# Third trunk of a decoder step spread over all its gathers, with the sample's scores in another tile

## The chip, the cores and the metric

The kernel runs on one core of a Trainium2 chip. The metric is the device time of one execution in microseconds (us). Three executions of the kernel before took 4216.0, 4216.5 and 4228.5 us, median 4216.5.

## What is computed

Two layers of a decoder for two request groups that share their weights: 512 prompt tokens, and a sample of 8 sequences of 8 tokens. Everything is float32. Cut to what matters:

```python
def layer(x, p):
  h = rmsnorm(x, g_mix); b, c, ha, u, v, ga, gb = split(h @ w_in)       # 1024 x 7168
  o_a = (b * conv3(c * ha)) @ w_a_out
  o_b = (gelu(u) * spatial_gate(layernorm(gelu(v)))) @ w_b_out
  x += (sigmoid(ga) * o_a + sigmoid(gb) * o_b) @ w_mix_o
  x += cross_attention(rmsnorm(x), 256 memory tokens)                   # w_xq, w_xk, w_xv, w_xo
  t = rmsnorm(x, g_ffn); q = t @ w_pq                                   # 8 heads x 2 halves of 128
  s1, i1 = top_k(q1 . sub_keys1, 16); s2, i2 = top_k(q2 . sub_keys2, 16)
  top, pos = top_k(all pairs s1 + s2, 16)                               # 8 heads: 128 experts a token
  x += sum over the 128 experts e of softmax(top) * gelu(t . U[e]) * V[e]   # U, V: 16384 x 1024
```

## The kernel before

**Passes.** The tokens are five tiles of 128 rows. Group 0 holds tiles 0 and 1 (prompt), group 1 holds tiles 2 and 3 (prompt) and tile 4 (the 64 sample rows). There are four passes: p = 0 and 2 are group 0 in layers 0 and 1, p = 1 and 3 are group 1. A pass has a *trunk* (all up to the scores against the sub-keys), then *top-k* (the 16 best of each list, the expert ids and gates), then its *picks*: for each of 128 expert places one gather of 128 rows of U (tile `urow`) and one of V (`vrow`), 0.5 MB each. A 64-row sample tile is folded on 128 partitions and needs 64 picks. So the passes have 256, 320, 256 and 320 picks, 1152 in all.

**Steps.** A step is one pick. GpSimd (POOL) issues in step m the U gather of pick m and the V gather of pick m - 8 (L851, six buffers for each). VectorE (DVE) multiplies U rows with the token's vector and sums (a *dot*, L1458), ScalarE (ACT) makes the weights (L1224, L1226), and V rows are added up with them eight steps later, on DVE (a *sum*, L1474) or on TensorE (PE) by a diagonal matrix (L908). `plan_sums` lists which picks PE sums: in pass 1 the first 72 (they are merged into X on DVE, L1440) and the last 56. In passes 0 to 2 the dots read the token's vector from SBUF (tile T), in pass 3 from PSUM.

**Trunk beside picks.** The trunk of pass p runs beside the picks of pass p - 1. PE, ACT and DVE each run their part of it in a fixed order of jobs, such as ("n", 0, i), the first norm of tile i, transposed and copied out of PSUM; ("v", i); ("c", 0) to ("c", 7) and so on. `phase_jobs` lists the jobs with an owner and a cost, and `places` turns the costs into the step at which each one's result is taken: a stretch of jobs gets a stretch of steps, in proportion to cost. Between jobs an engine does its peer work up to that step (`peer_to`). PE starts a job at the place of the job before it. The third trunk (p = 2) has three stretches: jobs before ("c", 0) over steps 266 to 336, then up to the queries over 336 to 520, then the queries and scores.

**Weights.** SyncE (SP) loads the weights as 136 units of 2 MB into a ring of three buffers (L813); a unit's load is issued when the jobs that read the unit three before it are done on PE. The first three units of the third trunk are v0, v1 and c0.

**Top-k.** That of a pass's tile 0 runs ahead of the pass. Later tiles' top-k (`top_k`) is cut into pieces that DVE does between steps; `topk_window` gives the stretch of steps. For pass 1, which begins at step 256: tile 1 over steps 256 to 310, tile 2 over 310 to 336. Until then their scores lie in `S`: S[0] in RB, S[1] in KV (first half), S[2] (the sample's) in RB[2 DM : 3 DM]. RB also holds F1, into which ACT copies the c jobs, so that ACT waits before ("c", 0) of pass 2 until all top-k of pass 1 is done (L1299). KV[2 DM : 4 DM] holds the transposed sub-keys `skT` while scores are made, and at other times the mixer's gate weights `sgT` and the memory values `vmem`.

Of the kernel before, what the change touches and what calls it, by code (L numbers as in the profile page):

```python
# [23 lines left out]
P = 128  # L24
DM = 1024
# [26 lines left out]
WIDE = 64  # L52
CLOSE = 56
OVER = 3
TILE1 = 54
LATEST = 20
CARRIED = (-50, -41, -32, -23, -14, -5, 14, 38)
CARRY = 54
# [43 lines left out]
def topk_window(p, i):  # L102

    if p == 2 * DEPTH - 1:
        return step_base(p) + (CARRY + 2 if i == 1 else NSEL * (i - 1) + OVER), step_base(p) + NSEL * i - (8 if i == 1 else LATEST)
    if p % 2:
        return step_base(p) + (0, TILE1)[i - 1], step_base(p) + (TILE1, 2 * HEAD)[i - 1]
    if p:
        return step_base(p) + OVER, step_base(p) + NSEL - LATEST
    return step_base(p) + FIRST, step_base(p) + FIRST + WIDE  # L110
# [21 lines left out]
def phase_jobs(g):  # L132

    nt = len(GROUPS[g])
    fm, last = 8 * ncols(g) * 4 / 2290, 7.1

    def tm(i, n):
        return last if i else 13.7 * n - last * (n - 1)

    def block(kind, a, owner):  # L140
        return [((kind, BLK * a + i), owner, 1, fm) for i in range(BLK)]

    jobs = [(("par",), "act", 1, 0.2)]
    if g:
        jobs += [(("st",), "act", 1, 1)]
    jobs += [(("sw",), "dve", 2, 1)]
    if g:
        jobs += [(("sw64",), "dve", 1, 1)]
    jobs += [(("n", 0, i), "dve", 2, 2 if i else 14) for i in range(nt)]
    jobs += [(("v", i), "act", 2, tm(i, nt)) for i in range(nt)]  # L150
    for a in range(2):
        jobs += block("c", a, "act")
        if a == 0:
            jobs += [(("lg",), "dve", 2, 1), (("lb",), "dve", 2, 2 * nt)]
        jobs += block("h", a, "dve") + block("b", a, "dve") + block("u", a, "act")
    if g:
        jobs += [(("zo",), "act", 2, 1)]
    jobs += [(("mx", c), "dve", 1, 2.5) for c in range(KC)]
    for a in range(2):
        jobs += block("ga", a, "act") + block("oa", a, "dve") + block("gb", a, "act") + block("ob", a, "dve")  # L160
    jobs += [(("mo", i), "dve", 2, tm(i, nt)) for i in range(nt)]
    if not g:
        jobs += [(("mt", m), "dve", 2, 1) for m in range(MC)]
        jobs += [(("k", m), "act", 2, tm(m, MC)) for m in range(MC)]
        jobs += [(("vv", m), "act", 2, tm(m, MC)) for m in range(MC)]
    jobs += [(("kt", m), "act", 2, 1) for m in range(MC)]
    jobs += [(("n", 1, i), "dve", 2, 2 if i or g else 14) for i in range(nt)]
# [12 lines left out]
    if g:  # L180
        jobs += [(("os", b), "act" if b == NSEQ - 1 else "none", 2, 3.5) for b in range(NSEQ)]
        jobs += [(("ot",), "act", 1, 3)]
    jobs += [(("fg",), "row", 2, 2)]
    jobs += [(("xo", i), "dve", 2, tm(i, nt)) for i in range(nt)]
    norms = [(("n", 2, i), "act", 2, 2) for i in range(nt)]
    jobs += norms[:-1] + [(("sk", 0), "act", 2, 2), (("sk", 1), "act", 2, 2)] + norms[-1:]
    for h in range(PH):
        jobs += [(("pq", c), "act", 1, fm) for c in queries_before(h)]
        jobs += [(("sc", h), "act", 2, 2)]
    return jobs  # L190
# [20 lines left out]
def places(p):  # L211

    mine = phase_jobs(p % 2)
    late = [k for k, j in enumerate(mine) if j[0] == ("pq", 0)][0]
    early = [k for k, j in enumerate(mine) if j[0] == ("c", 0)][0]
    if p == 0:
        score = {("sc", h): (0, 0, 3, 8, 13, 18, 24, 29)[h] for h in range(PH)}
        at, out = 0, []
# [162 lines left out]
def decoder_step(nc, A, O):  # L381
# [17 lines left out]
    with ExitStack() as ctx:  # L399
# [71 lines left out]
        spent = m16[:, :, :].rearrange("p (h i) n -> p h i n", i=2)  # L471
        sel = spent[:, :, 1, :]
        part_of = m16[:, :, :].bitcast(U16).rearrange("p (h i) n -> p h i n", i=2)[:, :, 0, :].rearrange("p h (j n) -> p h j n", j=2)
        S = [RB[:, 0:2 * DM], KV[:, 0:2 * DM], RB[:, 2 * DM:3 * DM]]
        XN = RV[:, :].rearrange("p (t d) -> p t d", t=3)
        VT = XN
        XN_APART = RB[:, 2 * DM:5 * DM].rearrange("p (t d) -> p t d", t=3)
        mT_of = [RV[:, 0:KC * ncols(g)].rearrange("p (c n) -> p c n", c=KC) for g in range(2)]
        PT = RV[:, 0:8 * GC].rearrange("p (i n) -> p i n", i=8)
        probs_of = [[RB[:, F + DM:F + 2 * DM], RB[:, F:F + DM]], [RV[:, 2 * DM:3 * DM], RB[:, F:F + DM]]]  # L480
        sgT = KV[:, 2 * DM:3 * DM].rearrange("p (g t) -> p g t", g=KC)
        sgT64 = KV[0:NS, 3 * DM:3 * DM + 8 * NS].rearrange("p (g t) -> p g t", g=KC)

        kT = KV[:, 0:2 * DM].rearrange("p (c n) -> p c n", c=KC)
# [385 lines left out]
        def _(pe):  # L870
# [97 lines left out]
            def trunk(p):  # L968
# [40 lines left out]
                for c in range(KC):  # L1009
                    begin((p, "mx", c))  # L1010
                    out = pf((p, "mx", c))
                    pick_row = ident[0:KC, c:c + 1].to_broadcast([KC, P])
                    pe.matmul(out[:, 0:GC], pick_row, SGB.unsqueeze(1).to_broadcast([KC, 2, P]), start=True, stop=False)
                    for i in range(2):
                        m = pe.matmul(out[:, i * P:(i + 1) * P], VT[:, i, c * P:(c + 1) * P], sgT[:, c, :], start=False, stop=(i == 1))
                    if g:
                        pe.matmul(out[:, GC:GC + NS], pick_row, SGB[:, 0:NDEC].unsqueeze(1).to_broadcast([KC, NSEQ, NDEC]),
                                  start=True, stop=False)
                        m = pe.matmul(out[:, GC:GC + NS], VT[0:NS, 2, c * P:(c + 1) * P], sgT64[:, c, :], start=False, stop=True)
                    end(m)  # L1020
# [134 lines left out]
        def _(act):  # L1155
# [106 lines left out]
            def trunk(p):  # L1262
# [35 lines left out]
                act.activation(std[:, 0:nt], bna[:, 0:nt, 1], ACT.Sqrt, bias=eps[:, :]).then_inc(ln_std, 1)  # L1298
                n = ncols(g)  # L1299
                if p:  # L1300
                    act.wait_ge(idx_done, turns_to(p - 1, len(GROUPS[(p - 1) % 2]) - 1 if g == 0 else 0))
                for a in range(2):
                    for c in range(BLK * a, BLK * a + BLK):
                        evac((p, "c", c), F1[:, c, 0:n], pf((p, "c", c)))
# [25 lines left out]
                if not g:  # L1330
                    for m in range(MC):
                        evac((p, "k", m), ktok[:, m, :], pt((p, "k", m)))
                    for m in range(MC):
                        evac((p, "vv", m), vmem[:, m, :], pt((p, "vv", m)))
                if p:
# [81 lines left out]
        def _(dve):  # L1417
# [292 lines left out]
            def trunk(p):  # L1710
# [42 lines left out]
                        rep = dve.tensor_copy(s64[:, c], sgw8[:, c, :].unsqueeze(1).to_broadcast([NS, NSEQ, NDEC]))  # L1753
                    rep.then_inc(sg8_rep, 1)
                take((p, "sw"))
                done(dve.tensor_tensor(sgT, chunks(pt((p, "sw"))), tri[:, :].unsqueeze(1).to_broadcast([P, KC, P]), ALU.mult))
                if g:
                    take((p, "sw64"))
                    done(dve.tensor_tensor(sgT64, chunks(ps[0:NS, BANK[p, "sw64"], :]),
# [213 lines left out]
```

## Time and profile before

| | before |
|---|---|
| median of three runs | 4216.5 us |
| profiled execution | 4221.2 us |
| its span | 4219.5 us |
| busy: PE, DVE, POOL, ACT | 81%, 71%, 62%, 23% |
| moved by DMA | 1518.7 MB, mean 360 GB/s |
| mean granted TensorE clock | 0.91 |

The profiled execution took 4.7 us more than the median. A *stretch* below is a part of the span, in us from its start. The U gathers are issued in order, so that the number of them in a stretch gives the steps it holds. By that count pass 0 has steps 0 to 255 (up to 1414.5 us) and step 256 begins at 1414.5 us; 1493 us is step 284, 1617 us step 325, 1650 us step 337 and 1890 us step 409.

### The profile page before, as it was taken

What the parts mean: (1) busy time and instruction counts of PE and PEld (TensorE: products, weight loads), DVE (VectorE), ACT (ScalarE), POOL (GpSimd) and SP (SyncE); (2) the same over time, 40 slices, a digit from 0 to 9 for tenths busy, and PEclk for the clock granted to TensorE, in tenths of its full rate; (3) what the DMA queues carried; (4) which work ended last, traced back from release to release, by engine and by line L of the source; (5) the groups of instructions that cost most, each with busy time, mean ns of one, the idle gap of its engine ahead of it and who ended that gap; (6) DMA issues with size and microseconds to landing.
All of it is one profiled execution on the core that took longest, in us unless ns stands there. A gap on an engine that the chain in (4) does not pass through costs nothing. (4 is left out here: it accounts for less than half of the span.)

```text
span 4219.5 us, 36666 instructions
## 1 busy us (share of the span) xinstructions
PE 3406.9 (81%) x11120; PEld 2028.9 (48%) x11120; DVE 2976.8 (71%) x5923; ACT 950.3 (23%) x2768; POOL 2620.0 (62%) x2318
## 2 busy tenths in 40 slices
PE   9999989999899678877656959897888866765655
PEld 6875645675645224765344625664545422222211
DVE  2110488987677867887878688997868777676776
ACT  1001231122322322012213321121313222221221
POOL 0000275676667677776767676776756777777775
PEclk9999999999999999978878989899989999989877
DMA  5344598999999999999999989999999999999998
GB/s 190 137 145 174 207 366 332 402 383 374 386 390 399 346 351 387 402 404 406 409 400 401 403 314 373 403 399 407 364 404 389 363 409 409 397 410 409 409 410 333
DMA packets 461419, 1518.69 MB, mean 360 GB/s; under 512 B 41124, under 2 KB 45540, under 8 KB 461224
## 3 DMA queue, kind: packets, MB, share of 16 engines
q0 software_dynamic: 331776, 1208.11, 73.5%
q1 hardware_dynamic: 129448, 308.25, 19.5%
q8 instruction: 90, 1.47, 0.1%
q14 instruction: 105, 0.86, 0.1%
HBM read 1508.97 MB, written 7.23 MB: 359 GB/s over the span
## 5 line engine op out<-in xcount | busy, mean ns | idle before, releaser
L851 POOL DMA_INDIRECT urow<-in_peer_u_dram,idx x1152 | 1349.7, 1172 | 1133.7 <-DVE idx L1583 481.8
L851 POOL DMA_INDIRECT vrow<-in_peer_v_dram,idx x1152 | 1268.1, 1101 | 446.0 <-issue 313.9
L908 PE MATMUL ps<-vrow,diag 128*128 128x512 f32 x1900 | 1009.0, 666 | 438.3 <-DMA vrow<-in_peer_v_dram,idx 393.7
L933 PE MATMUL ps<-RH,W 128*128 128x256 f32 (+1 forms) x4608 | 1173.5, 416 | 94.5 <-DVE RH L1740 42.5
L1458 DVE CUSTOM_DVE_ANT_0 urow<-urow,T 128x1024 f32<-128x1024 f32 x768 | 938.2, 1223 | 265.3 <-DMA urow<-in_peer_u_dram,idx 242.0
L933 PEld LDWEIGHTS ps<-RH,W 128*128 128x128 f32 x4608 | 898.1, 196 | 371.9 <-DVE RH L1740 43.5
L908 PEld LDWEIGHTS ps<-vrow,diag 128*128 128x128 f32 x1900 | 362.2, 206 | 1039.4 <-issue 866.7
L1474 DVE SCALAR_TENSOR_TENSOR X<-vrow,wts,X 128x1024 f32<-128x1024 f32 x598 | 769.3, 1286 | 129.1 <-issue 111.7
L1458 DVE CUSTOM_DVE_ANT_0 urow<-urow,ps 128x1024 f32<-128x1024 f32 x320 | 389.2, 1219 | 220.5 <-DMA urow<-in_peer_u_dram,idx 216.3
L1224 ACT ACTIVATE gel<-dots 128x4 f32<-128x4 f32 x288 | 59.1, 205 | 1997.1 <-DVE dots L1458 1955.8
L933 PE MATMUL ps<-RB,W 128*128 128x256 f32 (+1 forms) x1024 | 259.0, 414 | 12.3 <-DVE RV L1842 7.1
L952 PE MATMUL ps<-W,RB 128*128 128x512 f32 (+1 forms) x576 | 258.2, 609 | 5.0 <-DVE RB L1863 4.7
L1226 ACT ACTIVATE wts<-gel,gate 128x1 f32<-128x1 f32 x1152 | 245.1, 283 | 9.3
L933 PEld LDWEIGHTS ps<-RB,W 128*128 128x128 f32 x1024 | 199.1, 195 | 69.5 <-DVE RV L1842 7.9
L1239 ACT ACTIVATE diag<-ident,wts 128x128 f32<-128x128 f32 x475 | 167.9, 391 | 127.5 <-PE ps L908 126.5
L952 PE MATMUL ps<-W,RV 128*128 128x512 f32 (+1 forms) x320 | 142.8, 606 | 60.6 <-DVE RV L1848 60.6
L952 PEld LDWEIGHTS ps<-W,RB 128*128 128x128 f32 (+1 forms) x576 | 107.8, 189 | 151.6 <-issue 144.9
L952 PE MATMUL ps<-W,RH 128*128 128x512 f32 (+1 forms) x320 | 144.1, 604 | 19.4 <-DVE RH L1740 19.4
L952 PEld LDWEIGHTS ps<-W,RV 128*128 128x128 f32 (+1 forms) x320 | 58.0, 184 | 143.7 <-issue 81.3
L1260 ACT ACTIVATE RB<-ps 128x256 f32<-128x256 f32 (+3 forms) x134 | 52.7, 418 | 299.2 <-PE ps L933 245.8
L1224 ACT ACT_TABLE_LOAD x74 | 94.9, 1283 | 80.4 <-issue 63.4
L952 PEld LDWEIGHTS ps<-W,RH 128*128 128x128 f32 (+1 forms) x320 | 57.8, 183 | 101.8 <-issue 81.1
(246 smaller groups left out, 2325.1 us busy)
## 6 DMA issues: line engine op xcount, KB each, us to landing
W<-in_w_in_dram SPq DMA_DIRECT2D x56, 2048.0 KB, 18.9
W<-in_w_pq_dram SPq DMA_DIRECT2D x16, 2048.0 KB, 18.8
urow<-in_peer_u_dram,idx POOLq DMA_INDIRECT x1152, 11.4
vrow<-in_peer_v_dram,idx POOLq DMA_INDIRECT x1152, 11.5
W<-in_w_a_out_dram SPq DMA_DIRECT2D x8, 2048.0 KB, 19.1
W<-in_w_b_out_dram SPq DMA_DIRECT2D x8, 2048.0 KB, 19.0
W<-in_w_mix_o_dram SPq DMA_DIRECT2D x8, 2048.0 KB, 14.1
W<-in_w_xq_dram SPq DMA_DIRECT2D x8, 2048.0 KB, 16.1
```

The costliest lines, as they stand in the source:

```text
L851: return pool.indirect_dma_start(ring[:, slot, :], None, table, bass.IndirectOffsetOnAxis(ap=idx[:, q % TSLOT, e:e + 1], axis=0))
L908: o = pe.matmul(ps[:, bank + b, :], diag[:, pe_turn[m] % NDIAG, :], vrow[:, m % NV, b * 512:(b + 1) * 512], start=m in pe_first, stop=m in ...
L933: m = pe.matmul(pf(name), slot(u)[:, k, c % BLK * P:c % BLK * P + P], src[:, k, 0:ncols(name[0] % 2)], start=(k == 0), stop=(k == KC - 1))
L952: m = pe.matmul(ps[0:rows, BANK[p, kind, i] + a, :], src[:, k, i * P:i * P + rows], row_slot((p, kind, n))[:, k % 4, a * 512:(a + 1) * 512 ...
L1224: ch.link(act.activation(gel[:, :], dots[:, at, :], ACT.Gelu_apprx_tanh))
L1226: w = act.activation(wts[:, at, j:j + 1], gel[:, j:j + 1], ACT.Copy, scale=gate[:, q % TSLOT, e + j:e + j + 1])
L1239: act.activation(diag[:, pe_turn[m] % NDIAG, :], ident[:, :], ACT.Copy, scale=wts[:, m // GRP % WRING, m % GRP:m % GRP + 1]).then_inc(diag ...
L1260: act.activation(out, in_, func).then_inc(act_evac, 1)
L1458: dve.tensor_tensor_reduce(urow[:, m % NU, :], urow[:, m % NU, :], rows, 1.0, 0.0, ALU.mult, ALU.add, dots[:, n % WRING, m % GRP:m % GRP + ...
L1474: dve.scalar_tensor_tensor(out=out, in0=vrow[:, m % NV, :], scalar=wts[:, m // GRP % WRING, m % GRP:m % GRP + 1], in1=base, op0=ALU.mult, ...
```

## The change

Four edits:

- **Top-k windows of pass 1.** TILE1 is 104 instead of 54 and the end of the last window is TILE2 = 152 instead of 80: tile 1 over steps 256 to 360, tile 2 over 360 to 408.
- **Places.** The third trunk has one stretch from step 266 to 520 for all jobs before the queries. The first norm's copies cost 3 and 1.3 instead of 14 and 2, in every trunk. In steps: ("n", 0, 1) of pass 2 moves from 293 to 269, ("v", 0) from 325 to 280, ("c", 0) from 337 to 286, ("h", 0) from 346 to 296, ("ob", 7) from 442 to 419, ("vv", 0) from 474 to 461; the queries and scores stay. In passes 1 and 3 the copies and v move 2 to 4 steps ahead: ("n", 0, 0) from 44 to 42 and from 591 to 588, ("v", 0) from 53 to 49 and from 601 to 597. The PSUM banks of many jobs are other ones.
- **Scores.** S[2] lies in KV[2 DM : 3 DM], over the half of `skT` that a head's score no longer needs when it is copied there. `sgT` of group 0 lies in KV[3 DM : 4 DM].
- **Waits.** ACT waits before ("c", 0) for the top-k of tile 0 alone, and in pass 2 for that of the sample tile before it copies the memory values ("vv").

```diff
-TILE1 = 54
+TILE1 = 104
+TILE2 = 152
...
-        return step_base(p) + (0, TILE1)[i - 1], step_base(p) + (TILE1, 2 * HEAD)[i - 1]
+        return step_base(p) + (0, TILE1)[i - 1], step_base(p) + (TILE1, TILE2)[i - 1]
...
-    jobs += [(("n", 0, i), "dve", 2, 2 if i else 14) for i in range(nt)]
+    jobs += [(("n", 0, i), "dve", 2, 1.3 if i else 3) for i in range(nt)]
...
-    if p % 2:
-        stretches = [(0, late, begin, end - CLOSE)]
-    else:
-        stretches = [(0, early, begin, step_base(p - 1) + 2 * HEAD), (early, late, step_base(p - 1) + 2 * HEAD, end - CLOSE)]
+    stretches = [(0, late, begin, end - CLOSE)]
...
-        S = [RB[:, 0:2 * DM], KV[:, 0:2 * DM], RB[:, 2 * DM:3 * DM]]
+        S = [RB[:, 0:2 * DM], KV[:, 0:2 * DM], KV[:, 2 * DM:3 * DM]]
...
-        sgT = KV[:, 2 * DM:3 * DM].rearrange("p (g t) -> p g t", g=KC)
+        sgT_of = [KV[:, (3 - g) * DM:(4 - g) * DM].rearrange("p (g t) -> p g t", g=KC) for g in range(2)]
...
-                    act.wait_ge(idx_done, turns_to(p - 1, len(GROUPS[(p - 1) % 2]) - 1 if g == 0 else 0))
+                    act.wait_ge(idx_done, turns_to(p - 1, 0))
...
+                    if p:
+                        act.wait_ge(idx_done, turns_to(p - 1, len(GROUPS[1]) - 1))
                     for m in range(MC):
                         evac((p, "vv", m), vmem[:, m, :], pt((p, "vv", m)))
```

In the orders below, a number such as L952 is a line of the kernel it is from; in the changed kernel the same line stands one to three lines higher. On PE, at the start of the third trunk, before: L922 are transposes (RV: the first norm), L952 the v projection, and two L908 are the sum of one pick.

```order
L922 MATMUL ps<-ident,PAR 128x48
L908 MATMUL ps<-vrow,diag 128x512 x16
L922 MATMUL ps<-ident,TMP 128x128 x8
L908 MATMUL ps<-vrow,diag 128x512 x4
L922 MATMUL ps<-ident,RV 128x128 x8
L908 MATMUL ps<-vrow,diag 128x512 x44
L922 MATMUL ps<-ident,RV 128x128 x8
L908 MATMUL ps<-vrow,diag 128x512 x6
L952 MATMUL ps<-W,RH 128x512 x2
```

The same place in the changed kernel (L919, L949, L905), and behind it the first c jobs (L930):

```order
L919 MATMUL ps<-ident,PAR 128x48
L905 MATMUL ps<-vrow,diag 128x512 x16
L919 MATMUL ps<-ident,TMP 128x128 x8
L905 MATMUL ps<-vrow,diag 128x512 x2
L919 MATMUL ps<-ident,RV 128x128 x8
L905 MATMUL ps<-vrow,diag 128x512 x2
L919 MATMUL ps<-ident,RV 128x128 x8
L905 MATMUL ps<-vrow,diag 128x512 x2
L949 MATMUL ps<-W,RH 128x512 x4
...
L949 MATMUL ps<-W,RH 128x512 x10
L905 MATMUL ps<-vrow,diag 128x512 x10
L930 MATMUL ps<-RH,W 128x256 x8
```

The second transpose stood behind 22 sums of the first and stands behind one now; the c jobs stand among sums, where before they stood behind all 72 of them.

On DVE, where the first norm of the third trunk is copied out of PSUM (L1740), before, amid the second half of tile 1's top-k (`tops` and `pos` are its last selection):

```order
L1611 MAX_INDEX pos<-tops,KV 128x8 x8
L1458 ISA urow,dots<-urow,T 128x1024
L1458 ISA dots 128x1
L1740 TENSOR_TENSOR RH<-ps,PARC 128x8x128
```

And in the changed kernel (L1739), where tile 1's top-k has just begun:

```order
L1755 TENSOR_TENSOR KV<-ps,tri 128x1024
L1457 ISA urow,dots<-urow,T 128x1024
L1457 ISA dots 128x1
L1610 MAX_INDEX i<-m,KV 128x8 x8
L1739 TENSOR_TENSOR RH<-ps,PARC 128x8x128
```

The copy moved ahead past most of the pieces of that top-k.

On DVE further on in the changed kernel, at about step 375: L1457 is a dot, L1473 a sum, L1611 a piece of the sample tile's top-k, L1841 a product of the mixer.

```order
L1611 MATCH_REPLACE KV<-m,KV 128x128 x8
L1457 ISA urow,dots<-urow,T 128x1024
L1457 ISA dots 128x1
L1473 SCALAR_TENSOR_TENSOR X<-vrow,wts,X 128x1024
L1841 TENSOR_TENSOR RV<-ps,RV 128x256
```

Before, all top-k pieces of pass 1 stood ahead of step 336, where nearly every sum was PE's; now some of them stand among sums on DVE.

## Rows read from the trace of the kernel before

**Rows 1.** The page: GB/s moved in 40 equal slices of the span

```profile
GB/s 190 137 145 174 207 366 332 402 383 374 386 390 399 346 351 387 402 404 406 409 400 401 403 314 373 403 399 407 364 404 389 363 409 409 397 410 409 409 410 333
```

**Rows 2.** Stretches: their length, and columns as the first line names them

```profile
core 0: us, PE busy (x) PEld busy (x) DVE busy (x) ACT busy (x) POOL busy (x), PEclk, DMA share, GB/s
1493.00:1617.00 124.00, 97.82 (x218) 37.83 (x219) 88.28 (x265) 27.49 (x94) 99.06 (x82) 1.00 0.95 347
1650.00:1890.00 240.00, 198.31 (x820) 160.23 (x820) 200.63 (x286) 34.15 (x119) 176.87 (x144) 0.88 1.03 404
1890.00:2400.00 510.00, 361.31 (x1221) 238.72 (x1220) 393.83 (x607) 130.84 (x356) 348.49 (x306) 0.85 1.03 404
2340.00:2420.00 80.00, 80.00 (x283) 50.84 (x282) 59.98 (x216) 27.29 (x88) 57.30 (x53) 1.00 1.02 406
600.00:900.00 300.00, 294.20 (x1020) 188.77 (x1020) 270.39 (x601) 58.30 (x157) 197.53 (x162) 0.94 0.96 362
2600.00:2800.00 200.00, 188.44 (x665) 131.09 (x664) 190.78 (x414) 30.92 (x96) 135.65 (x112) 0.90 1.03 401
```

**Rows 3.** U gathers on POOL in stretches: busy us (number), clock, DMA share, GB/s

```profile
1414.50:1493.00 78.50, 30.83 (x28) 0.93 0.97 359
1493.00:1617.00 124.00, 46.21 (x41) 1.00 0.95 347
1617.00:1650.00 33.00, 11.65 (x12) 0.95 1.02 392
1650.00:1890.00 240.00, 91.17 (x72) 0.88 1.03 404
```

**Rows 4.** SP's queue in order of time: start, us, what, count

```profile
1309.22 71.47 SPq L813 DMA_DIRECT2D W<-in_w_in_dram  x3
...
1627.06 1.05 SPq L813 DMA_DIRECT2D W<-in_w_in_dram  x2
```

**Rows 5.** POOL's groups: two of 1415 to 1615 us, one of 3400 to 3600

```profile
L851 POOL DMA_INDIRECT vrow<-in_peer_v_dram,idx x67 | 82.3, 1228 | 20.4 <-issue 15.6 <-PE ps L908 4.9
L851 POOL DMA_INDIRECT urow<-in_peer_u_dram,idx x68 | 77.0, 1133 | 20.7 <-issue 20.7
...
L851 POOL DMA_INDIRECT urow<-in_peer_u_dram,idx x78 | 75.8, 972 | 23.8 <-issue 22.6 <-DVE dots L1458 1.2
```

**Rows 6.** The page: the gathers' DMA queue; issues of a weight unit

```profile
q0 software_dynamic: 331776, 1208.11, 73.5%
...
W<-in_w_in_dram SPq DMA_DIRECT2D x56, 2048.0 KB, 18.9
```

**Rows 7.** PE's groups on lines L908 and L952, 1493 to 1650 us

```profile
L908 PE MATMUL ps<-vrow,diag 128*128 128x512 f32 x204 | 98.5, 612 | 31.8 <-DMA vrow<-in_peer_v_dram,idx 27.0 <-ACT diag L1239 4.7
L952 PE MATMUL ps<-W,RH 128*128 128x512 f32 x64 | 29.4, 592 | 0.0
```

**Rows 8.** PE in order of time: start, us; sums beside a projection

```profile
2341.14 3.62 PE L933 MATMUL ps<-RH,W 128*128 128x256 f32 x16
2344.59 5.31 PE L908 MATMUL ps<-vrow,diag 128*128 128x512 f32 x12
2349.74 0.59 PE L933 MATMUL ps<-RH,W 128*128 128x256 f32 x2
```

**Rows 9.** DVE on tile KV, 1414.5 to 1650 us: busy us (instructions)

```profile
1414.50:1650.00 235.50, 40.82 (x202) 0.97 0.97 357
```

**Rows 10.** DVE's groups of the short convolution, 1660 to 1900 us

```profile
L1814 DVE SCALAR_TENSOR_TENSOR RB<-TMP,PARC,RB 128x256 f32<-128x256 f32 x16 | 7.8, 485 | 0.6
...
L1811 DVE TENSOR_SCALAR RB<-TMP,PARC 128x256 f32<-128x256 f32 x8 | 3.7, 458 | 0.0
```

**Rows 11.** Start of the fourth trunk, in order of time: a copy, a gather

```profile
2517.36 1.20 DVE L1740 TENSOR_TENSOR RH<-ps,PARC 128x1024 f32<-128x1024 f32 x1
...
2505.36 10.79 POOL L851 DMA_INDIRECT vrow<-in_peer_v_dram,idx  x1 [0.30 <-issue]
```

**Rows 12.** Waits (us, times, longest): of 1493 to 1617 us, of 600 to 760

```profile
PEld ps L908 <- ACT diag L1239: 23.3, 15, 3.2
...
DVE bns L1768 <- ACT RV L1296: 13.5, 3, 11.7
```

More of the change, by code:

```diff
@@ L214, in places @@
     late = [k for k, j in enumerate(mine) if j[0] == ("pq", 0)][0]
-    early = [k for k, j in enumerate(mine) if j[0] == ("c", 0)][0]
     if p == 0:
@@ L1014, in trunk @@
                     for i in range(2):
-                        m = pe.matmul(out[:, i * P:(i + 1) * P], VT[:, i, c * P:(c + 1) * P], sgT[:, c, :], start=False, stop=(i == 1))
+                        m = pe.matmul(out[:, i * P:(i + 1) * P], VT[:, i, c * P:(c + 1) * P], sgT_of[g][:, c, :], start=False, stop=(i == 1))
                     if g:
@@ L1755, in trunk @@
                 take((p, "sw"))
-                done(dve.tensor_tensor(sgT, chunks(pt((p, "sw"))), tri[:, :].unsqueeze(1).to_broadcast([P, KC, P]), ALU.mult))
+                done(dve.tensor_tensor(sgT_of[g], chunks(pt((p, "sw"))), tri[:, :].unsqueeze(1).to_broadcast([P, KC, P]), ALU.mult))
                 if g:
```

## The prediction

> **What bounds the kernel now.** Start with the page's GB/s by slices [rows 1]. From slice 8 on most slices lie at 400 to 410: there the kernel moves bytes as fast as it ever does, and only bytes could be saved. The lower slices are where time can be won. Two of them (346, 351) are the 14th and 15th, the start of pass 1, and the third trunk is what could fill them. The views by stretches show that place [rows 2, 3]: from 1493 to 1617 us (steps 284 to 324) 41 picks go by in 124 us, 3.02 us each, at 347 GB/s; from 1650 to 2400 us it is 404. SP's queue tells why: the first three units of the third trunk are issued from 1309 to 1381 us, and the next two only at 1627 us [rows 4]. Between them nothing but gathers is to be moved, and POOL issues these no faster: 1.13 us for one, 1.23 for the other, and 0.30 idle before each (20.7 / 68) make 2.97 us a pick [rows 5]. A pick is 1208.11 MB / 1152 = 1.049 MB, 2.60 us at 404 GB/s; a unit is 2.097 MB, 5.19 us [rows 6]. So every such pick leaves 0.4 us of DMA time unused, and a unit per 13 picks or fewer would keep DMA full.
>
> **What the change moves there.** The loads of h0 and b0 go out 3 steps behind the place of ("v", 0) (step 328, 1627 us, against 325). That place goes to 280, so they go out at about step 284, 1493 us. From then a unit is read every 7 to 8 steps, and until step 337 eight are loaded (h0, b0, u0, c1, h1, b1, u1, ga0) where before it was two. **If only DMA counted**, the gain would be the unused part of 1493 to 1650 us: 124 x 347 = 43.0 MB take 106.5 us at 404, 17.5 less; 33 x 392 = 12.9 MB take 32.0, 1.0 less. 18.5 us in all.
>
> **But PE has to do it.** In steps 264 to 336 PE also sums every pick of the pass. By the starts of consecutive matmuls [rows 8] a 512-column one takes (2349.74 - 2344.59) / 12 = 0.429 us and a 256-column one (2344.59 - 2341.14) / 16 = 0.216 us, at full clock. A sum is four of the first (204 in 53 steps [rows 7], less the records that are missing), 1.72 us; a job c, h, b or u is 16 of the second, 3.45 us; the v projection 64 of the first [rows 7], 27.5 us.
>
> - *Steps 269 to 283*: 15 sums (25.8) and v (27.5), 53.3 us. Before, 15 picks took 15 x 2.95 = 44.2. This is **9 us more**, since v had 32 steps and has 11.
> - *Steps 284 to 336*: 53 sums (91.2), 26 jobs (89.7), 32 small matmuls of the gain rows (4): 185 us. DMA would want 53 x 2.60 + 8 x 5.19 = 179. PE is the later one, by little. With 1% for its waits it is 187 us, where before it was 157: **30 us more**.
> - *Given back*: six units fewer are to be loaded behind step 336, where DMA is the bound at 404 [rows 2]: **31.1 us less**. PE may also be some steps further behind POOL at step 336 than before, when its sums end; six V buffers less one landing of about 8 us, at 2.95 us each, let it be 10 us late, of which I take **6 us less**. At 1650 us before, the two units just issued are still on the way; in the changed kernel about one is: **3 us less**.
>
> The stage therefore comes out at 9 + 30 - 31.1 - 6 - 3 = **1 us less**: DMA's idle time is filled, but PE's pace takes the place of POOL's. The bounds: 18.5 less if PE's work hides, and 12 more if it doesn't overlap as well as in the two lines above (5% idle on 240 us).
>
> **Top-k beside sums on DVE.** From step 337 DVE does the sums itself. In 1650 to 1890 us (72 steps) it is busy 200.6 us [rows 2]. Convolutions worth 7.8 + 3.7 us leave for earlier steps [rows 10]. Tile 1's top-k is at most 40.8 us (all DVE work on KV [rows 9]), of which 24 / 104 falls here, 9.4; the sample's has half the lists, 20.4, all here. Together 218.9 us of a DMA time of 72 x 2.60 + 8 x 5.19 = 228.7: 96% busy. At 95% the fourth trunk moved 401 GB/s [rows 2]; 3 / 404 of 229 us is **1.7 us more**. If it were as in 600 to 900 us (362 GB/s, with PE at 98% too) it would be 24 more; PE has little to do here (8 units x 13.8 = 110 us and the mixer), so I stay by the first row. In steps 256 to 336 DVE gets lighter, which hides: POOL doesn't wait for it there. Behind step 408 fewer units remain, still one per less than 13 steps, so that stretch keeps its 404.
>
> On whether thinner top-k makes the gathers themselves quicker: beside dots that read the vector from SBUF a gather takes 1.13 to 1.23 us, beside dots that read it from PSUM 0.97, with top-k in both stretches [rows 5]. The Trainium skill (SBUF — State Buffer, "Who interferes with whom") says that a VectorE instruction with two SBUF inputs contends with a GpSimd one that reads SBUF; by that rule, with which the trace agrees, the dots set the price, and moving top-k saves nothing. I count nothing. The skill also has a rule against any filling: by DMA: Bandwidth & Descriptors, "Where 436 GB/s comes from", HBM to SBUF traffic is bound at about 358 GB/s for a core. With it 347 would be nearly full, and the 18.5 us above would be 124 - 43.0 / 0.358 = 4; this trace shows 404 over 750 us, so I give it no chance.
>
> **First norms of passes 1 and 3.** The copies and v go 2 to 4 steps ahead. In pass 3 they fall on steps 588 and 589, where DVE is behind already: one gather there is 10.8 us long, and the copy at step 591 starts 12 us after it [rows 11]. Three copies of at most 1.2 us ahead of the dots cost up to 3.6 us; loads that start 4 steps earlier save 4 x 0.4 = 1.6. In pass 1 DVE waits 11.7 us for v [rows 12], with 7 steps between copies and v before and after, so this stays, and PE, 98% busy in 600 to 900 us, starts four steps earlier on a job list that it is behind with: up to 12 us less, but six sums of its own (10 us) now fall into it. For both together I take **3 us less**, between -8 and +6.
>
> **The rest**: the sample's scores in KV, `sgT` in another quarter and the other banks change no instruction's size. ACT's wait in front of the memory values is for a top-k that ends by step 408, and the job is at 461; it is 53 steps covered.
>
> **Sum**: -1 + 1.7 - 3 = -2.3 us on the profiled 4221.2, so 4218.9; on the median of 4216.5 it is **4214 us**.
>
> **Rivals.**
> 1. *PE's work hides and DMA's idle time is simply filled.* For it: from 2340 to 2420 us PE is busy all 80 us with sums and queries, and still 406 GB/s move [rows 2]. Against it: the load there is 3.1 us a step, and here 3.5. Gain 18.5 - 1.7, and 1 to 3 of the norms less or more: 4216.5 - 16.8 = 4199.7, with part of v's 9 us lost 4202. Chance 0.22.
> 2. *Slower: PE idles amid the merged stretch.* In 1493 to 1617 us it waits 23.3 us for ACT's diagonals and its sums wait for V rows too [rows 12, 7]; that cost nothing while PE had 26 us to spare in 124 [rows 2]. Each idle us counts once PE is what is waited for. 23.3 us in 41 steps are 0.57 a step, over 68 steps 39: 4214 + 39 = 4253 if all stay, 4234 if half do. It decides from 15 us on (12.6 + 2.3), 6% of the 240. Against it: such waits mostly end when PE is late. Chance 0.13.
> 3. *v comes too late for DVE*, as in pass 1: DVE stops at step 280 for some 11.7 us, of which the six buffers hide a part: 8 more, 4222. Chance 0.12.
>
> **How the numbers follow.** The forecast (a gain or loss under 10 us) has 0.53. Faster by over 0.3% (12.6 us, below 4203.9; about what a measurement can tell from no change) is rival 1 for the most part and a tail of the forecast: 0.25. Slower by as much (above 4229.1) is rival 2 and a little of 3: 0.16. Within it: 0.59. The range from 4199 to 4231 takes in rival 1 and 3, the bounds -18.5 and +12 of the stage, and leaves out most of rival 2.
>
> **What would show it.** Right: SP issues two units at about step 284 and then one each 7 or 8 steps; between steps 269 and 336 PE is busy over 95% and a pick takes about 3.5 us at 360 to 380 GB/s; step 337 comes 30 to 40 us later than at 1650 us, and what is lost is regained by step 576. Wrong: PE well under 90% there with 400 GB/s (rival 1), or picks over 3.8 us (rival 2); or DVE's wait on L1768's sort at step 280 (rival 3). Picks of steps 337 to 408 over 3.3 us would make the top-k term wrong.

## The result

The changed kernel took 4233.4 us (median of 42 runs, 4222.1 to 4243.8), the kernel before 4224.7 on the same chips (42 runs, 4216.0 to 4234.2): **ratio 1.0020, 95% interval 1.0014 to 1.0026**, slower by 8.7 us. The forecast was 2.3 us faster. Its 4214 rested on the first three runs' 4216.5, which lie 8 us under the median of the 42, so of the 19 us between 4214 and 4233 about 8 are the base and 11 the kernel.

### The profile page after: what moved, and what is told of

The parts are those of the page before. It is cut to its first block and busy times, and to the rows that moved or that the text cites. A ratio compares the mean times of both kernels' runs of the same rounds, so it can differ in the third digit from the quotient of the medians.

```text
span 4231.8 us, 36659 instructions
## 1 busy us (share of the span) xinstructions
PE 3395.3 (80%) x11120; PEld 2039.4 (48%) x11120; DVE 2972.9 (70%) x5923; ACT 956.7 (23%) x2772; POOL 2636.2 (62%) x2318
## 5 line engine op out<-in xcount | busy, mean ns | idle before, releaser
L848 POOL DMA_INDIRECT vrow<-in_peer_v_dram,idx x1152 | 1288.9, 1119 | 496.2 <-issue 314.8
L905 PE MATMUL ps<-vrow,diag 128*128 128x512 f32 x1900 | 992.3, 659 | 396.6 <-DMA vrow<-in_peer_v_dram,idx 365.8
L930 PE MATMUL ps<-RH,W 128*128 128x256 f32 (+1 forms) x4608 | 1181.2, 417 | 89.4 <-DVE RH L1739 33.7
L1457 DVE CUSTOM_DVE_ANT_0 urow<-urow,T 128x1024 f32<-128x1024 f32 x768 | 937.3, 1224 | 235.9 <-DMA urow<-in_peer_u_dram,idx 201.0
L930 PEld LDWEIGHTS ps<-RH,W 128*128 128x128 f32 x4608 | 900.8, 196 | 379.8 <-issue 51.6
L1473 DVE SCALAR_TENSOR_TENSOR X<-vrow,wts,X 128x1024 f32<-128x1024 f32 x598 | 769.9, 1287 | 126.9 <-issue 106.3
L905 PEld LDWEIGHTS ps<-vrow,diag 128*128 128x128 f32 x1900 | 366.8, 206 | 959.3 <-issue 829.3
L1457 DVE CUSTOM_DVE_ANT_0 urow<-urow,ps 128x1024 f32<-128x1024 f32 x320 | 389.4, 1220 | 221.1 <-DMA urow<-in_peer_u_dram,idx 216.9
L930 PE MATMUL ps<-RB,W 128*128 128x256 f32 (+1 forms) x1024 | 259.5, 414 | 20.9 <-DVE RV L1841 11.8
L949 PE MATMUL ps<-W,RB 128*128 128x512 f32 (+1 forms) x576 | 256.0, 606 | 3.2 <-DVE RB L1862 2.9
L930 PEld LDWEIGHTS ps<-RB,W 128*128 128x128 f32 x1024 | 198.0, 194 | 80.3 <-DVE RV L1841 14.5
L949 PE MATMUL ps<-W,RV 128*128 128x512 f32 (+1 forms) x320 | 143.8, 610 | 70.4 <-DVE RV L1847 70.4
L949 PEld LDWEIGHTS ps<-W,RB 128*128 128x128 f32 (+1 forms) x576 | 107.3, 188 | 148.2 <-issue 143.3
L949 PE MATMUL ps<-W,RH 128*128 128x512 f32 (+1 forms) x320 | 143.9, 602 | 9.8 <-DVE RH L1739 8.0
L949 PEld LDWEIGHTS ps<-W,RV 128*128 128x128 f32 (+1 forms) x320 | 58.3, 185 | 154.3 <-issue 82.1
L1473 DVE SCALAR_TENSOR_TENSOR ps<-vrow,wts,ps 128x1024 f32<-128x1024 f32 x75 | 96.7, 1289 | 9.3 <-DMA vrow<-in_peer_v_dram,idx 2.4
```

What stands on the lines that cost most here:

```text
L848: return pool.indirect_dma_start(ring[:, slot, :], None, table, bass.IndirectOffsetOnAxis(ap=idx[:, q % TSLOT, e:e + 1], axis=0))
L905: o = pe.matmul(ps[:, bank + b, :], diag[:, pe_turn[m] % NDIAG, :], vrow[:, m % NV, b * 512:(b + 1) * 512], start=m in pe_first, stop=m in ...
L930: m = pe.matmul(pf(name), slot(u)[:, k, c % BLK * P:c % BLK * P + P], src[:, k, 0:ncols(name[0] % 2)], start=(k == 0), stop=(k == KC - 1))
L949: m = pe.matmul(ps[0:rows, BANK[p, kind, i] + a, :], src[:, k, i * P:i * P + rows], row_slot((p, kind, n))[:, k % 4, a * 512:(a + 1) * 512 ...
L1457: dve.tensor_tensor_reduce(urow[:, m % NU, :], urow[:, m % NU, :], rows, 1.0, 0.0, ALU.mult, ALU.add, dots[:, n % WRING, m % GRP:m % GRP + ...
L1473: dve.scalar_tensor_tensor(out=out, in0=vrow[:, m % NV, :], scalar=wts[:, m // GRP % WRING, m % GRP:m % GRP + 1], in1=base, op0=ALU.mult, ...
```

## The profile after

The page's line of GB/s in 40 slices, which stood in [rows 1] for before:

```profile
 span 4231.8 us, 36659 instructions
GB/s 191 135 136 182 201 367 297 396 383 401 374 400 396 348 385 372 402 406 404 408 402 367 408 303 388 402 395 401 358 393 405 363 409 409 397 411 409 410 410 334
```

The 15th slice rose from 351 to 385, as meant. But the 7th (start of pass 1's trunk) fell from 332 to 297, and the 22nd, which was 401, is 367.

By the U gathers, each stretch's steps and what they took, third trunk (steps 256 to 284, to 337, to 409 and to 576), columns as in [rows 3]:

```profile
1421.00:1505.00 84.00, 32.65 (x29) 0.96 0.95 345
1505.00:1692.00 187.00, 58.31 (x54) 1.00 0.99 380
1692.00:1925.00 233.00, 85.88 (x73) 0.88 1.03 404
1925.00:2465.00 540.00, 198.83 (x167) 0.80 1.02 396
```

The same stretches with all engines (columns as in [rows 2]), the second and the third:

```profile
1505.00:1692.00 187.00, 187.00 (x651) 120.77 (x650) 106.52 (x279) 40.87 (x135) 113.38 (x107) 1.00 0.99 380
1692.00:1925.00 233.00, 177.90 (x688) 141.28 (x686) 212.20 (x382) 49.80 (x128) 174.05 (x145) 0.88 1.03 404
```

Steps 284 to 337 took 187 us, with PE busy in all of it: PE is the bound there, at 3.53 us a step. SP's queue, which stood in [rows 4]: 

```profile
1315.88 70.68 SPq L810 DMA_DIRECT2D W<-in_w_in_dram  x3
...
1513.65 175.15 SPq L810 DMA_DIRECT2D W<-in_w_in_dram  x8
```

The fourth unit goes out at 1513.65 us and eight go out in 175 us, where before nothing was issued until 1627.

This table gives where some steps begin, worked out by counting U gathers from the span's start (us). The e numbers are the experiments below.

| step | before | after | e1 | e3 | e5 | e6 | e9 | e11 |
|---|---|---|---|---|---|---|---|---|
| 0 | 485 | 488 | 489 | 487 | 489 | 487 | 489 | 489 |
| 48 | 626 | 628 | 634 | 630 | 631 | 631 | 635 | 635 |
| 64 | 686 | 702 | 690 | 706 | 690 | 691 | 697 | 696 |
| 256 | 1415 | 1421 | 1419 | 1427 | 1419 | 1420 | 1416 | 1416 |
| 337 | 1654 | 1692 | 1688 | 1683 | 1648 | 1676 | 1687 | 1671 |
| 409 | 1897 | 1925 | 1921 | 1922 | 1898 | 1917 | 1920 | 1912 |
| 576 | 2456 | 2465 | 2463 | 2461 | 2456 | 2457 | 2460 | 2453 |
| 832 | 3355 | 3368 | 3362 | 3362 | 3351 | 3352 | 3360 | 3351 |

Two places stand out between before and after. Steps 48 to 64 took 60 us and take 74, of which 10 come back by step 256. Step 337 comes 38 us later, and by step 576 all but 10 is back; 6 of those 10 were there at step 256 (3 of them already at step 0, where the fifteen profiles differ by up to 6 us whatever the kernel), so that the third trunk as a whole costs 4 us (1040.7 us before, 1044.4 after).

**Pass 1's v.** The changed kernel's PE in order of time:

```profile
626.10 5.39 PE L949 MATMUL ps<-W,RH 128*128 128x512 f32 x12 [1.47 <-DVE RH L1739]
631.33 1.88 PE L905 MATMUL ps<-vrow,diag 128*128 128x512 f32 x4
633.04 3.60 PE L949 MATMUL ps<-W,RH 128*128 128x512 f32 x8
...
659.48 1.88 PE L905 MATMUL ps<-vrow,diag 128*128 128x512 f32 x4
661.19 17.47 PE L949 MATMUL ps<-W,RH 128*128 128x512 f32 x40
```

The kernel before at the same place:

```profile
628.68 5.31 PE L952 MATMUL ps<-W,RH 128*128 128x512 f32 x12
633.83 1.88 PE L908 MATMUL ps<-vrow,diag 128*128 128x512 f32 x4
635.54 3.60 PE L952 MATMUL ps<-W,RH 128*128 128x512 f32 x8
638.98 1.88 PE L908 MATMUL ps<-vrow,diag 128*128 128x512 f32 x4
640.70 33.27 PE L952 MATMUL ps<-W,RH 128*128 128x512 f32 x76
```

Before, two sums of pass 0's picks stood inside v; now six do (the rows left out have the other four), each 1.7 us. v starts 2.6 us earlier and ends 4.7 later (678.7 against 674.0). DVE's list is in order: while it waits for v, no dot is done. Its first layer norm of v, after and before, with the wait in brackets:

```profile
665.88 1.29 DVE L1767 BATCH_NORM_STATS2 bns<-RV 128x6 f32<-128x512 f32 x2 [26.92 <-ACT RV L1293]
```

```profile
661.18 1.29 DVE L1768 BATCH_NORM_STATS2 bns<-RV 128x6 f32<-128x512 f32 x2 [11.70 <-ACT RV L1296]
```

The wait is 15.2 us longer: v comes 4.7 us later, and DVE asks for it 10.5 us earlier (at 639.0 against 649.5), four steps sooner. Waits of the changed kernel from 600 to 760 us (us in total, times, longest), which answer to [rows 12], and the same of the kernel before:

```profile
POOL vrow L848 <- PE ps L905: 21.5, 6, 5.0
```

```profile
POOL vrow L851 <- PE ps L908: 0.6, 2, 0.3
```

PE's sums are late as well: POOL waits 21.5 us for them, where it was 0.6. In the third trunk of the changed kernel (1440 to 1700 us) these are among the waits:

```profile
POOL vrow L848 <- PE ps L905: 47.0, 25, 7.6
...
DVE TMP L1793 <- PE ps L930: 16.8, 6, 10.9
DVE bns L1767 <- ACT RV L1293: 14.9, 2, 9.4
```

These are waits for PE's work, the last by way of ACT, which copies v; before, POOL waited 8.6 us for PE there and DVE 0.4 for v. Not every wait is one for PE: DVE also waits 43.8 us for U rows (70.8 before).

## Experiments

Every ratio is to the kernel before, measured on the same chip in the same rounds; 0.0010 is 4.2 us. The medians are from different chips, so that differences between experiments are given below by their ratios.

| | what it is | median us | ratio | interval |
|---|---|---|---|---|
| after | the change | 4233.4 | 1.0020 | 1.0014 to 1.0026 |
| e1 | after, old first norms in passes 1, 3 | 4228.0 | 1.0008 | 0.9999 to 1.0017 |
| e2 | before, new first norms in passes 1, 3 | 4228.4 | 1.0011 | 1.0000 to 1.0021 |
| e3 | after, half of PE's 72 sums on DVE | 4227.3 | 1.0006 | 0.9994 to 1.0017 |
| e4 | after, old top-k windows | 4229.5 | 1.0017 | 1.0007 to 1.0026 |
| e5 | after, all old places (top-k moved alone) | 4220.6 | 0.9991 | 0.9980 to 1.0001 |
| e6 | e1 and e3 together | 4219.7 | 0.9983 | 0.9973 to 0.9993 |
| e7 | before, half of PE's 72 sums on DVE | 4226.0 | 0.9999 | 0.9991 to 1.0008 |
| e8 | e3, v of passes 1, 3 at its old place | 4223.5 | 0.9993 | 0.9984 to 1.0003 |
| e9 | after, no PE sums inside pass 1's v | 4231.5 | 1.0018 | 1.0008 to 1.0027 |
| e10 | e6, no PE sums inside pass 1's v | 4220.7 | 0.9990 | 0.9981 to 0.9999 |
| e11 | e3, no PE sums inside pass 1's v | 4222.6 | 0.9998 | 0.9987 to 1.0010 |
| e12 | e11, old first norms in pass 3 | 4219.6 | 0.9986 | 0.9976 to 0.9996 |
| e13 | e6, new first norms in pass 3 | 4220.4 | 0.9985 | 0.9974 to 0.9997 |

### Which part costs: e1, e2, e4, e5

e1, the old costs where g is 1 (e2 is the same exchange the other way round in the kernel before):

```diff
-    jobs += [(("n", 0, i), "dve", 2, 1.3 if i else 3) for i in range(nt)]
+    jobs += [(("n", 0, i), "dve", 2, (2 if i else 14) if g else (1.3 if i else 3)) for i in range(nt)]
```

> The changed kernel with the first norm's costs put back to 14 and 2 in passes 1 and 3 alone (their trunks stand as in the kernel before); the third trunk keeps the change. Theory A (moving v ahead in pass 1 puts it among PE's sums, and DVE waits 26.9 us for it instead of 11.7): DVE's wait for v in pass 1 falls back to 11 to 13 us, and the kernel is 3 to 9 us faster than the changed one, 0 to +6 us against the kernel before. Rival B (all of the loss is the third trunk's): the time stays as the changed one's, +9 us against before, though the wait shrinks.

> The kernel before with the first norm's new costs in passes 1 and 3 alone, nothing of the third trunk's change. Theory A: DVE's wait for v in pass 1 is 25 us or more, and the kernel is 3 to 9 us slower than before. Rival B: no difference (within 2 us) of before.

e4 puts the windows back (TILE1 = 54, TILE2 = 80). e5 puts back the two stretches of the third trunk and all norm costs, so that only the top-k windows, the place of the scores and the waits stay changed.

> The changed kernel with the top-k windows of pass 1 as before (256 to 310 and 310 to 336), the trunk spread evenly all the same. Theory C (PE is the bound there): no difference of the changed kernel, within 3 us, since top-k is DVE's and DVE has idle time in steps 256 to 336. Rival D (DVE holds it back): 5 us or more slower than the changed kernel, since 72 steps of DVE get the pieces of 152.

> Only the top-k windows of pass 1, the sample's scores over the sub-keys and the moved ACT wait are changed; places and norm costs are those of the kernel before. Theory A+C (all loss is v of pass 1, and the third trunk is bound by PE): pass 1's stretch (steps 48 to 256) as before (785 to 791 us), steps 256 to 576 within 4 us of the kernel before's 1041, and the time within 3 us of before. Rival D (top-k pieces among DVE's sums cost): steps 337 to 409 take 6 us or more longer and the kernel is 5 us or more slower than before.

Measured: the first norms of passes 1 and 3 cost 0.0012, 5 us, in the changed kernel (after less e1) and 0.0011, 4.6 us, in the kernel before (e2). Both profiles with the new norms show the long wait for v (25.8 us in e2), and e1 has 9.2 again. With the windows back the time changes by less than the intervals (e4), so DVE's top-k is not what holds the spread trunk back.

Moving top-k alone costs nothing in the time (e5: at most 0.0001, and likelier a gain of some 4 us). But half of what rival D said is there in its profile: steps 337 to 409 took 250.0 us instead of 242.5. Steps 256 to 337 make up for it, with 229.6 instead of 238.9. The U gathers on POOL in these, before and in e5 (columns as in [rows 3]):

```profile
1415.10:1654.00 238.90, 89.87 (x81) 0.97 0.97 358
```

```profile
1418.80:1648.40 229.60, 83.25 (x81) 0.96 0.98 370
```

With fewer top-k pieces beside it a U gather takes 1.03 us instead of 1.11.

What is left is the spreading of the third trunk: e1 less e5 is 0.0017, 7 us, with some 6 us of uncertainty; steps 256 to 576 took 1044 us in e1 and 1037 in e5.

### PE as the bound of the third trunk: e3, e7, e6

```diff
-                span(b, b + head, step_base(p) + head + LAG + MERGE_LATE)
+                span(b, b + head, step_base(p) + head + LAG + MERGE_LATE, lambda m: p != 1 or m % 2 == 0)
```

> The changed kernel, but in the first 72 picks of pass 1 PE sums only every second one and DVE the others. Theory C (in steps 269 to 336 PE is the bound): PE is relieved of 36 x 1.72 = 62 us there, step 337 comes 20 to 35 us earlier than in the changed kernel, and the kernel is 10 to 18 us faster than it. Rival D (DVE, with top-k and the trunk's copies, is what holds the third trunk back): 36 more sums of 1.2 us on DVE make it slower by 5 us or more.

> The kernel before with only every second one of pass 1's first 72 picks summed by PE. Theory C: in the kernel before POOL's own pace (2.97 us a pick) holds these steps, not PE, so relieving PE gives nothing: steps 256 to 576 within 4 us of 1041. Rival (PE's sums are dear wherever they stand, or DVE's are cheaper): 6 us or more faster, as in the changed kernel.

> The changed kernel with the norm costs back in passes 1 and 3 and only every second one of pass 1's first 72 picks summed by PE. Theory A+C: both effects add: pass 1's stretch (steps 48 to 256) 785 to 789 us, steps 256 to 576 1032 to 1036 us against 1041 and 1044, so 5 to 9 us faster than the kernel before and 14 to 18 faster than the changed one. Rival (the halves don't add, the time won is lost behind): no faster than the kernel before.

Measured: the same edit is worth 0.0014 in the changed kernel (e3), 0.0025 with the old norms (e6 against e1), and 0.0001, nothing, in the kernel before (e7). So PE's pace is what the spread trunk waits for, and not in the kernel before. The gain of e3 is smaller than expected: 6 us and not 10 to 18, and steps 256 to 337 took 256 us where the changed kernel took 271, 15 less and not 20 to 35. With PE relieved of some 62 us DMA comes last in part of it (404 and 405 GB/s in the rows below). e7 also has the old top-k windows, so that DVE has less room for the sums there than in e3; steps 284 to 337 took 164 us in it, where the kernel before took 157. Stretches of the changed kernel (1500 to 1680 us):

```profile
1500.00:1560.00 60.00, 60.00 (x201) 35.32 (x200) 29.38 (x65) 14.70 (x40) 37.84 (x36) 1.00 0.98 376
1560.00:1620.00 60.00, 60.00 (x212) 40.05 (x211) 41.66 (x117) 11.51 (x43) 36.74 (x34) 1.00 1.01 390
1620.00:1680.00 60.00, 60.00 (x212) 40.06 (x211) 26.52 (x74) 12.91 (x45) 36.53 (x35) 1.00 1.00 377
```

and of e3:

```profile
1500.00:1560.00 60.00, 50.66 (x168) 30.85 (x167) 39.01 (x88) 12.87 (x37) 45.95 (x40) 0.91 1.01 384
1560.00:1620.00 60.00, 49.69 (x186) 34.61 (x185) 53.49 (x117) 9.11 (x36) 40.25 (x36) 0.99 1.03 404
1620.00:1680.00 60.00, 55.32 (x202) 38.85 (x201) 45.59 (x107) 9.24 (x35) 45.77 (x39) 0.96 1.03 405
```

PE falls from 60 to 50 to 55 of 60 us, and DMA comes up to 404: the hole is filled only when PE gets room. The third trunk takes 1034 us in e3 (1427 to 2461) against 1044. e6 beats both kernels, by 0.0017 and by 0.0037. It is 0.0008 under e5, though, which has top-k moved and nothing spread, with an uncertainty of 0.0014: that the spread trunk itself gains anything, even with half of the sums off PE, is not shown. e5 with half of the sums on DVE was not run.

### What of the first norms costs: e8 to e13

e8 leaves the copies ahead and puts v of the odd passes back by 12.4 of cost, with half of the sums on DVE as in e3. e9 ends PE's sums of pass 0 at pick 32 instead of 39 (DVE does those seven, six of which stood inside v), which empties v of them:

```diff
-                span(b, b + head, step_base(p) + head + LAG + MERGE_LATE)
+                span(b, b + head, step_base(p) + head + LAG + MERGE_LATE, lambda m: p or m < 33)
```

> As the changed kernel with half of pass 1's first sums on DVE, and v's first tile costs 12.4 more in passes 1 and 3: the norm's copies stay ahead (step 42), v's result is taken at step 53 as before and not at 49. Theory A (what costs is that DVE comes for v too soon, not the copies ahead): DVE's wait for v in pass 1 falls from 25.7 us to 10 to 17, and pass 1's stretch from 796 us to 785 to 790. Rival E (the copies themselves, in DVE's busiest steps, cost): the stretch stays at 793 or more.

> The changed kernel, in which PE sums the first 33 picks of the execution instead of the first 40, and DVE the seven others: no sum of PE stands inside pass 1's v projection any more. Theory (the loss comes from PE's sums inside v): six to seven sums of 1.72 us go, v ends 10 to 12 us earlier; DVE comes later by its own seven sums (some 8 us), so its wait for the first layer norm falls from 26.9 us to about 10; step 64 comes 8 to 10 us earlier than in the changed kernel (702 us), step 256 about 5 earlier, and the time is 4227 (4222 to 4231) against the changed kernel's 4233. Rival (v that starts four steps earlier on PE costs by itself, through the loads and the place of the copies): 4233, with step 64 at 700 or later. Rival 2 (the seven sums on DVE hold up the dots, so that the wait only changes its form): step 64 at 698 to 702, 4231 to 4235.

> The changed kernel with the first norm's old costs in passes 1 and 3, with every second of PE's first 72 sums of pass 1 on DVE (both as in the kernel that took 0.9983 of the time before), and besides with PE's sums of pass 0 ending at pick 35 instead of 39. Theory (PE's sums inside v cost time in pass 1, here too): DVE's wait there falls from 14.2 us to under 8, step 64 comes 3 to 5 us earlier than 690, and the time is 4216 (4211 to 4221), ratio 0.997 to 0.999. Rival (with the old places the wait is covered by the six buffers): the same as without, 4219 to 4221.

> The changed kernel with its early first norms kept, every second of PE's first 72 sums of pass 1 on DVE, and PE's sums of pass 0 ending at pick 32. If the only thing wrong with the earlier norms is the sums inside v, then here their earlier start is worth what the prediction gave it (3 us less): 4213 to 4219, as fast as or faster than the same kernel with the old norms (4219.7). If the earlier place itself costs, 4222 to 4228, as with every second sum alone (4227.3).

PE's v in e9:

```profile
629.75 43.62 PE L949 MATMUL ps<-W,RH 128*128 128x512 f32 x96 [2.59 <-DVE RH L1739]
```

DVE's layer norm in e9, and in e8:

```profile
660.59 1.28 DVE L1767 BATCH_NORM_STATS2 bns<-RV 128x6 f32<-128x512 f32 x2 [10.31 <-ACT RV L1293]
```

```profile
661.44 1.29 DVE L1767 BATCH_NORM_STATS2 bns<-RV 128x6 f32<-128x512 f32 x2 [10.41 <-ACT RV L1293]
```

In e9 v runs without a sum in it and takes 43.6 us, where it took 52.6. It is there at 660.6, 5.3 us earlier than in the changed kernel: **PE's sums inside v are what made it late**. The wait fell to 10.3 us as expected (10), but the other 11.3 us of that come from DVE, which now has seven sums to do and so arrives at 650.3. Those are no gain, and the time says so: step 64 comes 5 us earlier and not 8 to 10, and 4231.5 us, 0.0002 under the changed kernel, is in the range of the second rival (4231 to 4235), though step 64 (697) is 1 us ahead of that rival's range.

e11 is 0.0008, 3 us, under e3. Its 4222.6 us lie in the range of the early place costing by itself, and not in the 4213 to 4219 that stood for the sums inside v being all that is wrong. With the old norms (e10 on e6) the wait falls from 12.4 to 7.0 us and nothing is gained. e8 takes v at its old step with the copies still early and six sums still inside v: DVE waits 10.4 us where it waits 25.7 in e3, and the time is 0.0013, 5 us, under e3. Each of these differences is about as large as its uncertainty, so how the cost divides between v's later end and DVE's earlier asking is not shown.

The profiles, one execution each, show more up to step 256. From step 0 on, the kernels with the new norms and six sums inside v (after, e2, e3, e4) took 933 to 941 us, e8 930, those with the old norms 929 to 933, and those with the new norms and no sum inside v (e9, e11, e12) 927 to 928. The medians don't show as much.

What remained between the new and the old norms is 0.0015, 6 us (e11 less e6), as much as its uncertainty. e12 and e13 move them in pass 3 alone:

```diff
     mine = phase_jobs(p % 2)
+    if p == 3:
+        mine = [(j[0], j[1], j[2], 2 if j[0][2] else 14) if j[0][:2] == ("n", 0) else j for j in mine]
```

> The kernel with the early first norms, every second of PE's first 72 sums of pass 1 on DVE and PE's sums of pass 0 ending at pick 32 (4222.6 us), in which the first norm's old costs stand in pass 3 alone: the early place is left in pass 1 only. In nine profiles so far, steps 576 to 608 took 110 to 112 us where pass 3's norms were early and 107 to 109 where they were late. Theory (what is left of the early norms' cost is the start of the fourth trunk): steps 576 to 608 in 107 to 109 us, the time 4219 to 4221. Rival (the rest is in pass 1, where DVE now comes for v four steps earlier, or nowhere): 4222 to 4224, whatever these steps take.

> The kernel with the old places of the first norms in passes 1 and 3 and every second of PE's first 72 sums of pass 1 on DVE (4219.7 us), in which the early costs stand in pass 3 alone. Theory: steps 576 to 608 in 110 to 112 us instead of 107, the time 4222 to 4223. Rival (the early place costs in pass 1 alone): 4219 to 4220.

Steps 576 to 608 took what the theories said, 108.7 us in e12 and 110.0 in e13. They tell little: e12 is only 0.8 us under e11 there, and e4, with the new norms, has 109.3 where the kernel before has 109.2. The time went by the theory in e12 (0.0012, 5 us less than e11) and nearer to the rival in e13 (0.0002, 1 us more than e6). Each difference has an uncertainty of 6 us. Over steps 576 to 832, beside all of the fourth trunk, the profiles don't differ: 895 to 904 us with pass 3's new norms (eight kernels, mean 899.5) and 895 to 904 with its old ones (seven, mean 898.4). **This stays open**: pass 3's new norms cost between nothing and some 5 us.

## Why the prediction was wrong

**First norms: the step that failed.** The text took 3 us less, between -8 and +6; the runs show about 5 us more (0.0012 after less e1, 0.0011 by e2; 0.0023, 10 us, e3 less e6). For pass 1 it said that DVE's wait of 11.7 us for v "stays", with 7 steps between copies and v as before. Steps were counted, and not what PE does in them. The text even had six sums (10 us) that fall into PE's earlier start, but set them against up to 12 us of earlier start on PE's books alone. v started 2.6 us earlier. Six sums stand in it where two did, and these four more made it end 4.7 us later, while DVE asks for it 10.5 us earlier: the wait grew by 15.2 us. For pass 3 it had 3.6 us of copies less 1.6, which the runs neither confirm nor refute.

**The third trunk up to step 337: right.** Predicted were PE as the bound, 187 us for steps 284 to 336, picks of about 3.5 us at 360 to 380 GB/s, PE over 95% busy, two units issued at about step 284, and step 337 30 to 40 us later. Measured: 187 us, 3.53 us, 380 GB/s, 100%, eight units from 1513.65 us, and 38 us (six of them from before step 256). Only the first part was too dear: steps 269 to 284 took 3 us more (40.9 before, 43.7 after), not 9. e3, e6 and e7 show that PE is what holds this stretch.

**What is given back behind it: the second step that failed.** Predicted were 31.1 + 6 + 3 = 40 us less from step 337 on; it was 28 (801.8 us before, 773.7 after), so that the third trunk's term came out at +4 us in the profile instead of -1. The step in question is "that stretch keeps its 404". The changed kernel in three stretches of 2200 to 2320 us:

```profile
2200.00:2240.00 40.00, 16.53 (x66) 13.27 (x65) 33.26 (x44) 16.95 (x45) 25.48 (x22) 0.66 0.99 363
2240.00:2280.00 40.00, 30.92 (x77) 13.90 (x75) 35.93 (x45) 5.90 (x19) 32.09 (x27) 0.89 0.94 338
2280.00:2320.00 40.00, 22.05 (x96) 18.61 (x96) 32.98 (x41) 14.29 (x32) 31.78 (x28) 0.73 1.03 406
```

and SP's queue there, and before:

```profile
2181.29 0.39 SPq L810 DMA_DIRECT2D W<-in_w_pq_dram  x1
2201.02 0.74 SPq L767 DMA_DIRECT2D KV<-in_sub_keys_dram  x1
2269.85 50.27 SPq L810 DMA_DIRECT2D W<-in_w_pq_dram  x3
```

```profile
2207.68 0.39 SPq L813 DMA_DIRECT2D W<-in_w_pq_dram  x1
...
2272.84 38.91 SPq L813 DMA_DIRECT2D W<-in_w_pq_dram  x3
```

The last unit ahead of the queries goes out 26 us earlier than it did (2207.68 before), and the next one waits for the queries, whose place did not move: 89 us without a unit, where it was 65. It is the hole of [rows 3] in small, at another place. 80 us at 350 instead of 404 GB/s are 10.7 us, most of the 12 between 40 and 28. From 2200 to 2280 us e5, with the old places, moves 402 GB/s and the kernel before 401; e1, e3, e4 and e6 have the hole as well (352 to 365). No experiment filled it, so that it costs these 11 us is worked out from the rows and not shown.

**Top-k: small as said, but made of two larger halves.** Steps 337 to 408 took 233 us, 3.24 a pick, at 404 GB/s, with DVE 91% busy (96% were expected). The term was 1.7 us more. In e5, which moves top-k alone, these steps took 7.5 us more and steps 256 to 337 took 9.3 less, with U gathers of 1.03 us instead of 1.11. The text had said that a lighter DVE hides there and that moving top-k makes no gather quicker; by this one profile both are wrong, and that the sum comes out near nothing is luck. (The same paragraph's 24 us at 362 GB/s should be 26 or 27: 228.7 x 404 / 362 = 255.2. The sum doesn't use it.)

**The rivals.** Rival 1 (PE hides) fell: PE is busy in all of the 187 us. Rival 2 (PE idles there) fell by the same row. Rival 3 (v too late for DVE at step 280) came in part: DVE waits 14.9 us, 9.4 at a time, and with half the sums off PE 0.5 us. Since PE sets the pace there anyway, it is not a cost beside PE's.

So with the forecast's own terms, as measured: the third trunk +4 instead of -1 in the profile (+7 by e1 and e5), top-k about -4 instead of +1.7, the first norms +5 instead of -3. By e1 and e5 they come to about 8, and 8.7 were measured. That is no check of the parts, since the three are steps from one kernel to the next; each has 4 to 6 us of uncertainty.

## What to carry to other kernels

When a job of one engine's fixed list moves ahead, write out what else stands in that list between its new start and its end, and compare its new end with the moment the consumer will now ask for it: a distance in steps says nothing if the steps in between have other work. Spreading loads to fill one idle stretch takes them from a later one, so look for the next gap behind a stage whose place does not move. And if the filled stretch makes another engine the bound, relieve that engine in the same edit: here the spread trunk (e1, 1.0008) and half of PE's sums on DVE (e7, 0.9999) gained nothing alone, and together 0.9983. Top-k is moved in that as well, which alone gave 0.9991 (e5), so compare each part with the kernel without it before you keep it.

## What the runs showed of the hardware

A gather's time on POOL can be several times its usual 0.94 us. In all seven kernels with the old norms in pass 3 (before, e1, e5, e6, e7, e10, e12) one gather near step 592 took 10.79 us. In all eight with the new ones there were two: 8.33 to 8.35 us, and then 5.2 to 7.6. POOL in the changed kernel:

```profile
2518.55 0.94 POOL L848 DMA_INDIRECT vrow<-in_peer_v_dram,idx  x1 [0.30 <-issue]
2519.80 8.34 POOL L848 DMA_INDIRECT urow<-in_peer_u_dram,idx  x1 [0.30 <-issue]
2528.44 0.94 POOL L848 DMA_INDIRECT vrow<-in_peer_v_dram,idx  x1 [0.30 <-issue]
2529.69 7.56 POOL L848 DMA_INDIRECT urow<-in_peer_u_dram,idx  x1 [0.30 <-issue]
```

and DVE in the same time:

```profile
2519.62 1.20 DVE L1457 CUSTOM_DVE_ANT_0 urow<-urow,T 128x1024 f32<-128x1024 f32 x1
...
2526.05 1.27 DVE L1473 SCALAR_TENSOR_TENSOR X<-vrow,wts,X 128x1024 f32<-128x1024 f32 x1
2527.24 0.07 DVE L1610 MATCH_VALUE_LOAD i<-m,KV 128x8 f32 x1
...
2529.34 1.20 DVE L1457 CUSTOM_DVE_ANT_0 urow<-urow,T 128x1024 f32<-128x1024 f32 x1
...
2535.16 1.28 DVE L1473 SCALAR_TENSOR_TENSOR X<-vrow,wts,X 128x1024 f32<-128x1024 f32 x1
2540.51 1.23 DVE L1457 CUSTOM_DVE_ANT_0 urow<-urow,T 128x1024 f32<-128x1024 f32 x1 [4.07 <-DMA urow<-in_peer_u_dram,idx]
```

Both gathers last as long as DVE runs dots, sums and copies without a gap, and end 0.8 us after the last of these has ended (2528.14 after 2527.32, 2537.25 after 2536.44); between them, while DVE does the small top-k instructions, a gather takes 0.94. It happens elsewhere too: in all fifteen kernels one gather near step 155 took 14.05 us (in the kernel before it ended at 1053.17, after DVE's 1052.36) and one near step 723 took 12.0 or 14.3. In e9, e11 and e12, where DVE has seven more sums before pass 1's v, two gathers there took 6.0 and 8.3 us. The Trainium skill (SBUF — State Buffer, "Who interferes with whom") has a VectorE instruction with two SBUF inputs contend with a GpSimd one that reads SBUF, which agrees; that the holding can last for a whole run of such instructions is what these rows add. No experiment here took the cause apart.
